# Activation order, split rotation copies and block sums of squares in an eight-core decoder trunk kernel

## What was changed

Three things. In SLOT, the Gelus of chunks 2 and 3 come earlier: that of chunk 2 ahead of the Tanhs of chunks 2 and 3, that of chunk 3 behind them and ahead of the first exponentials. Norms 1, 3 and 4, and norm 6 for its first three blocks, add their 8 squares on GpSimd, 7 adds one after the other into one fp32 tile (the last into bf16), and TensorE makes one product with ones in place of 8; a square's buffer is given back by the add. The upper halves of the rotated keys and queries of pair 0 are copied by 4 DMAs that GpSimd issues, the lower halves by 4 of the sync engine, which issued all 8 before.

```diff
--- before.py
+++ after.py
@@ -135,6 +135,11 @@
 
     grp = FGROUPS[LAST]
     return grp[2:] + grp[:2] if s == 1 else grp
+
+
+def gathered(k, tb):
+
+    return k in (1, 3, 4) or (k == 6 and tb < NTB - 1)
 
 
 def width(tb):
@@ -460,7 +465,7 @@
 NHALF = 2 * NTB
 
 
-SLOT = [('gb', 0, 0), ('th', 0, 0), ('u', 0, 0), ('gb', 0, 1), ('u', 0, 1), ('cv', 1, 0), ('om', 0), ('ge', 0, 0), ('th', 0, 1), ('gt', 0, 2), ('x1', 1, 0), ('gt', 0, 3), ('oe', 0), ('ge', 0, 1), ('gb', 0, 2), ('x1', 1, 1), ('cv', 1, 1), ('om', 1), ('ca', 1, 0), ('gb', 0, 3), ('th', 0, 2), ('u', 0, 2), ('th', 0, 3), ('u', 0, 3), ('oe', 1), ('om', 2), ('xm', 1, 2), ('ge', 0, 2), ('ca', 1, 1), ('gt', 1, 1), ('oe', 2), ('om', 3), ('xm', 1, 3), ('ex', 0, 0), ('lm', 0, 0), ('ge', 0, 3), ('n2', 2), ('sc', 0, 0), ('x1', 1, 2), ('sc', 0, 1), ('gt', 1, 0), ('cv', 1, 2), ('hg', 0, 0), ('ex', 0, 1), ('oe', 3), ('hg', 0, 1), ('x1', 1, 3), ('cv', 1, 3), ('xm', 2, 0), ('ca', 1, 2), ('ca', 1, 3), ('ed', 3), ('lm', 0, 1), ('sq', 0), ('sq', 1), ('sq', 2), ('sq', 3), ('nm',), ('sc', 0, 2), ('sc', 0, 3), ('xm', 2, 1), ('hg', 0, 2), ('n2', 3), ('hg', 0, 3)]
+SLOT = [('gb', 0, 0), ('th', 0, 0), ('u', 0, 0), ('gb', 0, 1), ('u', 0, 1), ('cv', 1, 0), ('om', 0), ('ge', 0, 0), ('th', 0, 1), ('gt', 0, 2), ('x1', 1, 0), ('gt', 0, 3), ('oe', 0), ('ge', 0, 1), ('gb', 0, 2), ('x1', 1, 1), ('cv', 1, 1), ('om', 1), ('ca', 1, 0), ('ge', 0, 2), ('gb', 0, 3), ('th', 0, 2), ('u', 0, 2), ('th', 0, 3), ('u', 0, 3), ('ge', 0, 3), ('oe', 1), ('om', 2), ('xm', 1, 2), ('ca', 1, 1), ('gt', 1, 1), ('oe', 2), ('om', 3), ('xm', 1, 3), ('ex', 0, 0), ('lm', 0, 0), ('n2', 2), ('sc', 0, 0), ('x1', 1, 2), ('sc', 0, 1), ('gt', 1, 0), ('cv', 1, 2), ('hg', 0, 0), ('ex', 0, 1), ('oe', 3), ('hg', 0, 1), ('x1', 1, 3), ('cv', 1, 3), ('xm', 2, 0), ('ca', 1, 2), ('ca', 1, 3), ('ed', 3), ('lm', 0, 1), ('sq', 0), ('sq', 1), ('sq', 2), ('sq', 3), ('nm',), ('sc', 0, 2), ('sc', 0, 3), ('xm', 2, 1), ('hg', 0, 2), ('n2', 3), ('hg', 0, 3)]
 
 
 def rg_order():
@@ -848,6 +853,8 @@
         def win(s, m):
             return (WIN_B if s == 1 and m < 4 else WIN_A)[m % 4]
 
+        ACC = view(R2, 79936, F32, (NB,))
+        ACCB = [view(R2, o, BF16, (NB,)) for o in (81984, 83008)]
         WOUT = [view(R2, 36864 + i * 2048, BF16, (D,)) for i in range(10)]
         OUTS = [view(R0, 32768 + i * 16384, F32, (KD, NB)) for i in range(2)]
 
@@ -907,11 +914,13 @@
         wp_in = {k: counter("w%s_in" % k, 16) for k in "QKV"}
         rot_hi = counter("rot_hi")
         rot_in = [counter("rot_in%d" % i, 16) for i in range(2)]
+        rot_in_hi = [counter("rot_in_hi%d" % i, 16) for i in range(2)]
         spilled = [counter("spilled%d" % i, 16) for i in range(NTB)]
         reloaded = [counter("reloaded%d" % i, 16) for i in range(NTB)]
         wo_in = counter("wo_in", 16)
         stored = [counter("stored%d" % i, 16) for i in range(2)]
 
+        accd = counter("accd")
         squared, summed, logged, rooted, normed = (counter(n) for n in ("squared", "summed", "logged", "rooted", "normed"))
 
         up, gated, mixed, down, added = (counter(n) for n in ("up", "gated", "mixed", "down", "added"))
@@ -962,6 +971,10 @@
         def chunk_before(i, c):
 
             return (i, c - 1) if c else (i - 1, 3)
+
+        def let_go(k, tb, c):
+
+            return (accd, (k, tb, max(c, 1))) if gathered(k, tb) else (summed, (k, tb, c))
 
         def squares(k, tb):
             return SQ5 if k == 5 else SQ8 if k == 2 and tb < 2 else SQ
@@ -1027,6 +1040,12 @@
                 if what == "spin":
                     for n in range(st[1]):
                         matmul(PS(6, 0, 384), ONESM, C16.rearrange("p a b -> p (a b)"), True, True)
+                elif what == "nm" and gathered(*st[1:3]):
+                    _, k, tb, c, bank = st
+                    if c == KD - 1:
+                        fill(bank, logged, (k, tb))
+                        q.wait_ge(accd, (k, tb, c))
+                        matmul(PS(bank), ONESM, ACCB[tb % 2], True, True).then_inc(*summed.up((k, tb, c)))
                 elif what == "nm":
                     _, k, tb, c, bank = st
                     sq = squares(k, tb)
@@ -1175,7 +1194,7 @@
                     j = kt - 4 * qb
                     c0 = 128 * j if j > 0 else 0
                     for kind, tb in (("K", kt // 4), ("Q", qb)):
-                        for r in rot_in:
+                        for r in rot_in + rot_in_hi:
                             if (kind, p, tb) in r.at:
                                 q.wait_ge(r, (kind, p, tb))
                     for mp in range(2):
@@ -1248,11 +1267,11 @@
                         if tb:
                             q.wait_ge(summed, (k, 0, c))
                         elif c < 4:
-                            q.wait_ge(summed, (1, NTB - 1, c + 4))
+                            q.wait_ge(*let_go(1, NTB - 1, c + 4))
                     elif c >= 4:
-                        q.wait_ge(summed, (k, tb, c - 4))
+                        q.wait_ge(*let_go(k, tb, c - 4))
                     elif (k, tb) != (0, 0):
-                        q.wait_ge(summed, before(k, tb) + (c + 4,))
+                        q.wait_ge(*let_go(*before(k, tb), c + 4))
                     act(sq[c % len(sq)][:, 0:width(tb)], HT[:, c, ts(tb)], AF.Square).then_inc(*squared.up((k, tb, c)))
                 elif what == "rt":
                     _, k, tb, bank = st
@@ -1624,6 +1643,8 @@
                     q.wait_ge(turned, key + (1,))
                     if n >= 2:
                         q.wait_ge(rot_in[n % 2], KQ[n - 2])
+                        if key[1] and KQ[n - 2][1] == 0:
+                            q.wait_ge(rot_in_hi[n % 2], KQ[n - 2])
                     ins = tensor_tensor(XST[2 * (n % 2)], a_cos, b_sin, ALU.subtract)
                     if key[1]:
                         ins = tensor_tensor(XST[2 * (n % 2) + 1], b_cos, a_sin, ALU.add)
@@ -1723,6 +1744,19 @@
                     q.go(e.dma_start(out=WOUT[m % 10], in_=w_out_v[s][:, m, :])).then_inc(*wout_in[m % 10].up((s, m)))
                 elif what == "T" and not t_on_vector(*st[1:]):
                     turn_t(q, e, st)
+                elif what == "sq" and gathered(*st[1:3]) and st[3]:
+                    _, k, tb, c = st
+                    sq = squares(k, tb)
+                    q.wait_ge(squared, (k, tb, c))
+                    if c > 1:
+                        q.wait_ge(accd, (k, tb, c - 1))
+                    elif tb:
+                        q.wait_ge(accd, (k, tb - 1, KD - 1))
+                    elif k > 1:
+                        q.wait_ge(normed, ({3: 2, 4: 3, 6: 5}[k], NTB - 1, GAINS[{3: 2, 4: 3, 6: 5}[k]][0], KD - 1))
+                    if c == KD - 1 and tb >= 2:
+                        q.wait_ge(summed, (k, tb - 2, KD - 1))
+                    q.go(e.tensor_tensor(ACCB[tb % 2] if c == KD - 1 else ACC, sq[0] if c == 1 else ACC, sq[c % 4], ALU.add)).then_inc(*accd.up((k, tb, c)))
                 elif what == "rg_weights":
                     q.wait_ge(prod, (0, NFF - 1, 0, 4))
                     for half, dst in ((1, WRX), (0, WRB)):
@@ -1782,9 +1816,15 @@
                     n = order_of[key]
                     q.wait_ge(turned, key + (1,))
                     if n >= 2:
-                        q.wait_ge(rot_in[n % 2], KQ[n - 2])
+                        q.wait_ge(rot_in_hi[n % 2], KQ[n - 2])
                     b_cos, a_sin = TT8[4 * (n % 2) + 3], TT8[4 * (n % 2) + 1]
                     q.go(e.tensor_tensor(XST[2 * (n % 2) + 1], b_cos, a_sin, ALU.add)).then_inc(*rot_hi.up(key))
+                    q.wait_ge(rot_hi, key)
+                    dst = (KTB if key[0] == "K" else QTB)[0]
+                    for hm in range(4):
+                        q0 = (hm % 2) * 64 + 32
+                        ins = q.go(e.dma_start(out=dst[q0:q0 + 32, hm // 2, ts(key[2])], in_=XST[2 * (n % 2) + 1][hm * 32:hm * 32 + 32, :]))
+                        ins.then_inc(*rot_in_hi[n % 2].up(key))
                 elif what == "wo":
                     q.wait_ge(rot, ("K", 3, NTB - 1))
                     q.wait_ge(rot, ("Q", 3, NTB - 1))
@@ -1850,14 +1890,12 @@
                     x = order_of[(kind, p, tb)] % 2
                     dst = (KTB if kind == "K" else QTB)[p % 2]
                     q.wait_ge(rot, (kind, p, tb))
-                    if p == 0:
-                        q.wait_ge(rot_hi, (kind, p, tb))
                     if p == 1:
                         for t in range(NTB):
                             q.wait_ge(spilled[t], 0)
                     elif p >= 2:
                         q.wait_ge(s_ps, LAST_OF[(2 * p - 3, NTB - 1)])
-                    for hf in range(2):
+                    for hf in range(2 if p else 1):
                         for hm in range(4):
                             q0 = (hm % 2) * 64 + hf * 32
                             ins = q.go(e.dma_start(out=dst[q0:q0 + 32, hm // 2, ts(tb)], in_=XST[2 * x + hf][hm * 32:hm * 32 + 32, :]))
```

## The computation

```python
D_MODEL = 1024; BATCH = 8; SEQ = 2048; D_FF = 2816; LRU_WIDTH = 1024; N_HEADS = 8; QK_DIM = 64

def rmsnorm(x, g):
    xf = x.astype(jnp.float32)
    y = xf * lax.rsqrt(jnp.mean(xf * xf, axis=-1, keepdims=True) + EPS)
    return (y * g.astype(jnp.float32)).astype(x.dtype)

def swiglu_ffn(u, w_in, w_out):
    gate, up = jnp.split(u @ w_in, 2, axis=-1)
    return (jax.nn.silu(gate) * up) @ w_out

def apply_rope(t, cos, sin):
    t1, t2 = jnp.split(t.astype(jnp.float32), 2, axis=-1)
    c, s = cos[None, :, None, :], sin[None, :, None, :]
    return jnp.concatenate([t1 * c - t2 * s, t2 * c + t1 * s], axis=-1)

def rglru_block(u, ...):
    y = u @ w_in + b_in
    gate_branch, xb = jnp.split(y, 2, axis=-1)
    gate_branch = jax.nn.gelu(gate_branch, approximate=True)
    xb = causal_depthwise_conv(xb, conv_w, conv_b)
    g = jax.nn.sigmoid(block_diagonal(xb, gate_w) + gate_b)      # 4 blocks: gate_x, gate_a
    log_a = 8 * gate_a * jax.nn.log_sigmoid(lam)
    a = jnp.exp(log_a)
    b = jnp.sqrt(-jnp.expm1(2.0 * log_a)) * (gate_x * xb)
    h = scan(h_t = a_t * h_{t-1} + b_t)
    return (h * gate_branch) @ w_out + b_out

def reference(...):
    h = x
    for l in range(2):
        if l == 1:
            k1, k2, v = shared_kv(h, kv_norm, w_kv, cos, sin)    # rmsnorm, w_kv, rope on k1 and k2
        h = h + 0.5 * swiglu_ffn(rmsnorm(h, ffn1_norm[l]), ffn1_w_in[l], ffn1_w_out[l])
        u = rmsnorm(h, mix_norm[l])
        h = h + (rglru_block(u, ...) if l == 0 else diff_attn_layer(u, k1, k2, v, ...))
        h = h + 0.5 * swiglu_ffn(rmsnorm(h, ffn2_norm[l]), ffn2_w_in[l], ffn2_w_out[l])
    return rmsnorm(h, final_norm)
```

## Where the time went without the edit

| | us |
|---|---|
| median of 3 executions | 2647.0 (2644.72 to 2648.69) |
| the profiled execution | 2669.19 |
| span of its slowest core (2635.0 to 2667.5 over the cores) | 2667.5 |
| PE busy, on that core | 2508.9 (94%) |
| DVE busy | 1627.6 (61%) |
| ACT busy | 1118.5 (42%) |
| POOL busy | 403.5 (15%) |
| ACT table loads | 101.4 (79 of 1283 ns) |

### Its profile

One profiled execution on the slowest core, in us unless ns is written; L12 is line 12 of the kernel. 1 busy time (PEld: TensorE's weight loads), 2 busy tenths in 40 slices (PEclk: granted clock), 3 DMA queues, 4 the chain that ended last, 5 costly groups with the idle time before them and its releaser, 6 DMA issues.

```text
span 2667.5 us, 34510 instructions; the slowest of 8 cores (2635.0 to 2667.5 us)
## 1 busy us (share of the span) xinstructions
PE 2508.9 (94%) x13202; PEld 1176.0 (44%) x13356; DVE 1627.6 (61%) x2828; ACT 1118.5 (42%) x1780; POOL 403.5 (15%) x677
## 2 busy tenths in 40 slices
PE   7999999778889999999999999899999899999997
PEld 2444444333334444444444444455555544444443
DVE  2655565677755455657855665566666654655566
ACT  4232124688840311234123124277777753212225
POOL 0300000154313000000300000222222310200000
PEclk9999999999978899999999999999999999999999
DMA  6331235200113222303431232612020711223203
GB/s 176 52 60 23 33 48 79 32 1 1 32 17 52 42 34 40 48 1 73 92 58 32 33 72 102 156 30 45 21 42 21 181 29 24 46 42 56 40 8 127
DMA packets 64228, 139.92 MB, mean 52 GB/s; under 512 B 7744, under 2 KB 19392, under 8 KB 62912
## 3 DMA queue, kind: packets, MB, share of 16 engines
q0 software_dynamic: 32272, 84.95, 20.2%
q1 hardware_dynamic: 31792, 52.76, 6.0%
HBM read 193.25 MB, written 20.97 MB: 80 GB/s over the span
## 4 chain that ended last, share of the span: by engine, by line
PE 76%; ACT 9%; DVE 8%; issue 2%; POOL 2%; DMA 2%; SPq 1%; DVEq 0%; ACTq 0%; POOLq 0%
PE ps L1016 76%; ACT R L1226 7%; DVE R L1412 4%; DVE R L1415 2%; ACT L1226 2%; POOL R L1809 1%; SPq L1863 1%; DMA R<-wv_pairs 1%; DMA R<-R 1%; DMA R<-xT 0%; DVE ps L1415 0%; DVE R L1408 0%; POOL EC L1750 0%; POOL R L1779 0%; DVE EC L1669 0%
## 5 line engine op out<-in xcount | busy, mean ns | idle before, releaser
L1016 PE MATMUL ps<-R 128*128 128x512 f16 (+6 forms) x12826 | 2451.5, 352 | 123.8 <-DVE R L1412 54.0
L1016 PEld LDWEIGHTS ps<-R 128*128 128x128 bf16 (+2 forms) x12960 | 1141.4, 99 | 1410.5 <-issue 223.2
L1226 ACT ACTIVATE R<-ps 128x512 f32<-128x512 f32 (+6 forms) x925 | 609.7, 690 | 882.1 <-PE ps L1016 872.4
L1412 DVE SCALAR_TENSOR_TENSOR R<-ps,R 128x512 f32<-128x512 f32 (+1 forms) x680 | 458.8, 684 | 208.3 <-PE ps L1016 192.8
L1415 DVE TENSOR_TENSOR R<-R 128x512 f16<-128x512 f16 (+2 forms) x538 | 303.9, 581 | 224.9 <-ACT R L1226 208.2
L1415 DVE TENSOR_TENSOR R<-ps,R 128x512 f32<-128x512 f32 x288 | 192.2, 688 | 278.6 <-PE ps L1016 278.5
L1226 ACT ACTIVATE ps<-ps 128x512 f32<-128x512 f32 x128 | 74.5, 582 | 501.7 <-PE ps L1016 501.7
L1415 DVE TENSOR_TENSOR R<-R,ps 128x512 bf16<-128x512 f32 x224 | 153.0, 683 | 194.4 <-ACT R L1226 193.7
L1708 POOL DMA_DIRECT2D R<-ffn_w_in x88 | 47.2, 538 | 1333.8 <-PE ps L1016 1305.0
L1226 ACT ACTIVATE R<-R 128x512 bf16<-128x512 f32 (+2 forms) x357 | 202.1, 612 | 100.6 <-DVE R L1412 82.8
L1412 DVE SCALAR_TENSOR_TENSOR R<-R,EC 128x512 f16<-128x512 f32 (+4 forms) x392 | 218.3, 618 | 29.2 <-ACT R L1226 28.1
(11 more groups left out here) (39 smaller groups left out, 311.2 us busy)
## 6 DMA issues: line engine op xcount, KB each, us to landing
R<-ffn_w_in POOLq DMA_DIRECT2D x88, 512.0 KB, 5.4
R<-ffn_w_out POOLq DMA_DIRECT2D x88, 256.0 KB, 8.5
h_spill<-R SPq DMA_DIRECT2D x4, 2048.0 KB, 11.7
R<-R SPq DMA_DIRECT2D x256, 32.0 KB, 1.8
R<-h_spill SPq DMA_DIRECT2D x4, 2048.0 KB, 25.3
R<-xT SPq DMA_DIRECT2D x3, 2048.0 KB, 10.4
outT<-R SPq DMA_DIRECT2D x6, 1024.0 KB, 4.2
R<-rg_w_in POOLq DMA_DIRECT2D x2, 2048.0 KB, 22.1
```

The source lines that it names most:

```text
L1016: return q.go(e.matmul(out, lhsT, rhs, start=first, stop=final, skip_group_check=shared))
L1226: return q.go(e.activation(out, in_, func, bias=bias, scale=scale))
L1412: return q.go(e.scalar_tensor_tensor(out, in0, s, in1, op0, op1))
```

## On the chip

Change in run time: +0.53%.

The kernel after the change took 2662.5 us (median of 4, 2660.3 to 2663.9) against 2647.9 us before, a ratio of 1.0053 with a 95% interval of 1.0032 to 1.0073: about 15 us slower. The forecast was 2622 us. (On some executions here one half of the chip ran at a lower clock; those are left out, and where that leaves only one or two executions of an experiment the text says so.)

What follows compares the result with a forecast made beforehand. Recurrent halves were taken as bound by waits mostly over ACT, feed-forward ends by PE. Gains of 14 us (table loads), 11 us (sums) and 0 (rotation copies) made 25 us: 2622 us, 2606 to 2640 in 8 cases of 10.

Steps and rivals of the forecast that it cites:

- Two table loads of four go, 2.57 us a half, count two thirds: 14 us off.: Recurrent stage: last Gelu moved beside the Tanhs shares their table, 20.5 us over 8 halves, two thirds counted for remaining waits.
- 105 products less are 23 us, 12 given back to GpSimd's chain, 11 kept.: Four feed-forward ends: fifteen blocks lose 7 products of 0.22 us each; waits for GpSimd's adds give back about 12 us.
- no slower than assumed: Feed-forward ends: GpSimd's 7 dependent adds at about 1.3 us are 9.4 us; a block's 32 down products take 7 us.
- the 2 us forecast: First block of each feed-forward end: about 2 us of waiting expected; for most blocks other products cover the rest.
- not about 5: Last block before the recurrent stage: about 5 us of waiting expected, as GpSimd also has casts there.
- The split rotation copies lie under a TensorE that is nearly always busy: 0.: Rotation: splitting the copies was expected to gain 0 us, as they lie under a nearly always busy PE.
- The strongest way to the other side: Adds slowed to 2 us, about 3 us extra PE waits in 15 blocks, halves bound by PE and VectorE: 2656 us.

## Afterwards

### Why the prediction was wrong

The forecast was 2622 us, 26 us faster; the kernel took 2662.5 us against 2647.9, ratio 1.0053 (1.0032 to 1.0073). The main cause is two waits that the change itself made, each worth more than what its part saved: late exponentials in every half of the recurrent stage (+12.5 us, measured with the new order of the Gelus alone), and weight loads held behind adds in one in-order queue (TensorE idle for 16.8 us once).

**"Two table loads of four go, 2.57 us a half, count two thirds: 14 us off."** The loads went (79 to 63), the gain did not come, and the sign was wrong. The step that failed is to price the move by what it takes off ScalarE, and not by what it puts ahead of the work that TensorE and VectorE wait for. Ahead of the exponentials stood four Tanhs, done while TensorE made the gate product of chunk 2, the operand of its Gelu. With that Gelu in front of them, ScalarE idled 3.82 us and the Tanhs came after: in one half read closely, 12.02 us from its first Gelu to the load ahead of the exponentials in place of 8.56. That load leads to the scans and to TensorE's restart, 11.7 us later in both kernels. What the saved loads gave back did not cover this: from one half to the next, the load ahead of the first exponentials fell 1.0 to 2.4 us further behind, 12.5 us over seven such steps. With the new order alone the kernel took 2660.5 us against 2648.0. With both Gelus put behind the Tanhs it still took 2656.4 and 2656.9 us against 2646.4, since in most halves the gate product of chunk 3 must wait for the Gelu of chunk 2. That ScalarE, busy 25 to 29 us of 31, lay on the chain of waits was read rightly; that its idle time had a cause in TensorE's order was not. The price of a load was right too. The Trainium skill ("ScalarE activation tables: per-element evaluation and per-set limits", section "What a function is on this engine") has 1283 ns for a load, and the trace agrees with 1283 ns. What the saved loads bring by themselves was not isolated. With the Gelu of chunk 2 alone moved, and all 79 loads left, the kernel took 2663.7 us against 2646.4, 17 us slower; with both moved it was 12.5 us slower, though its exponentials come 1.1 us later still. That points to a few microseconds for 16 loads, but the intervals of the two ratios overlap.

**"105 products less are 23 us, 12 given back to GpSimd's chain, 11 kept."** With the squares added on GpSimd, and nothing else changed, the kernel took 2660.3 us against 2648.0. Two steps missed. First, the forecast looked at who waits for the adds and not at what stands behind them in GpSimd's queue. The loads of the first V, K and Q weights of attention went out at 1638.0 us before; after, at 1664.6 us, directly behind the seven adds (9.27 us, begun only as the squares came), and TensorE waited 16.8 us for the V weights. With those loads placed ahead of that block, one execution took 2642.7 us, 18 us faster than the sums alone, and the stretch into the first V product fell from 25.6 to 7.8 us, so the wait is the cause. Second, the gain was mis-sized: with the wait gone it is about 5 us, not 11. The adds were no slower than assumed (7 in 8.6 us, 1.17 us each in the mean), and TensorE waited 1.64 us for them in the first block of layer 2, near the 2 us forecast. But the last downs of the four layers kept only 1.9, 2.4, 1.8 and 1.2 us of the 6.2, 6.2, 6.2 and 4.6 us of products that went, so about 4 us a layer were given back and not 2. Under the last downs of layer 2 the rest is waits for VectorE, 2.21 and 2.26 us where there was one of 1.64 before. VectorE makes the adds to the residual and the scaling of the norm ahead of them, and had itself waited 3.32 us for ScalarE before it began; which of the two sets the pace there was not tested. At the entry to the recurrent stage the adds and the casts shared GpSimd as forecast, but the price was 2.6 us (25.0 to 27.6, with the sums alone) and not about 5; the new order of the Gelus adds 1.6 there. (The terms of that sum, 2 us in each of four ends and 5 more for one block, are 13 us, not 12.)

**"The split rotation copies lie under a TensorE that is nearly always busy: 0."** Wrong, by 9 us to the good side: with that part alone the kernel took 2638.9 us against 2648.0 (ratio 0.9961, 0.9940 to 0.9982). The forecast looked at 1330 to 1500 us, which is a feed-forward layer; the rotation lies at 1675 to 1715 us. There TensorE had waited 3.66 and 2.46 us for the copies and 2.81 us for VectorE, which itself had waited 11.4 us for its buffers to be copied out.

**The strongest way to the other side** was put on adds of 2 us and waits of 3 us in each of 15 blocks, for 2656 us. Slower at all had a chance of 0.05. The terms of that way come to more than its 2656 us: the 14 us not gained and 45 us of waits put 2622 us at 2681. The time came out beyond 2656 us, but not by this way: the adds took 1.17 us.

What stays open: what the saved loads are worth by themselves, how much of the loss in the recurrent stage came by the slightly lower clock there (0.91 against 0.93), and what sets TensorE's pace under the last downs once the products with ones are gone.

### What to carry to other kernels

A step moved earlier in an in-order queue brings its own wait with it: look up when its operand is ready, and what that wait will now hold up, before pricing what the move saves. When an engine is given new work, list all that stands behind that work in its queue, DMA issues above all, since one late load of weights can cost more than the whole saving, as here (16.8 us of waiting against about 5 us saved), and moving its issue ahead can take the wait away. And find the stage in the trace by an instruction that only it has (a weight's load, a tile's name), not by a guess at the time.

### What the runs showed of the hardware

GpSimd and VectorE took longer side by side in some pairs of instructions and not in others. The same cast on GpSimd, 128x512 fp32 to bf16, took 0.61 us at 610.10 and 1.61 us at 632.09, where VectorE's scan of SBUF operands (1.28 us from 632.00) ran beside it; VectorE's product of two SBUF tiles right after it, at 633.20, took 1.03 us in place of 0.67. On core 4, 7 of the 32 casts overlapped a scan, and each took 1.61 us; the other 25 took 0.61 to 0.62 us.

```profile
610.10 0.61 POOL L1802 CAST R<-R 128x512 bf16<-128x512 f32 x1
...
632.00 1.28 DVE L1585 TENSOR_TENSOR_SCAN R<-R 128x512 f32<-128x512 f32 x1
632.09 1.61 POOL L1802 CAST R<-R 128x512 bf16<-128x512 f32 x1
633.20 1.03 DVE L1434 TENSOR_TENSOR R<-R 128x512 f32<-128x512 f32 x1
```

The scans beside the casts kept their 1.28 us. The 105 adds of the sums, though VectorE was busy beside most of them too, took 1.17 us in the mean. That the overlap is the cause was read from the times alone and not tested.
